# One layer step (SSD, short conv, stick-breaking attention) on one core: scores on two row groups, and work of the SSD stage moved between engines

## What was changed

- Attention: the scores of both heads are computed together, alternating between the two halves of the rows, first 896 columns a head in four banks, then 384 columns in two of these banks once the bias has been added to the first group. The softplus parts are cut at 896 rather than 640, and the order of ScalarE's and VectorE's work, and where `tails` and the halves of units stand, is rewritten.
- SSD: ScalarE makes xde (eight activations a tile) and copies the first chunk state to `hin`. VectorE makes only xd, and does it right after the states.
- VectorE's wait for the stored gates moves from ahead of the first tile to behind its heads.
- The squares of y are summed by DMAs that add, in place of GpSimd's copy and adds.

```diff
-SCORE_PARTS = (slice(640, SCORES), slice(0, 640))
+SCORE_PARTS = (slice(896, SCORES), slice(0, 896))
...
 # ScalarE, attention
                 softplus_log(0)
-                softplus_high(0)
+                softplus_high(0, 0)
                 round_unit(U_ATT + 6, up, DT)
+                softplus_high(0, 1)
+                softplus_log(1)
                 weights(0)
+                softplus_high(1, 0)
+                softplus_high(1, 1)
                 round_unit(U_ATT + 7, up, DT)
-                softplus_log(1)
-                softplus_high(1)
                 round_unit(U_ATT + 8, up, DT)
                 weights(1)
...
 # ScalarE, SSD
+            def weigh_states(t):
+                act.wait_ge(xd_ready.sem, xd_ready.now(0, t))
+                act.wait_ge(dt_end_made, 1)
+                act.wait_ge(states_ready.sem, states_ready.now(0, t - 1))
+                for c in range(CH):
+                    for e in range(2):
+                        at = P * c + HD * e
+                        last = nc.scalar.activation(xde[:, c, HD * e:HD * e + HD], ps[:, turned_bank(t), at:at + HD],
+                                                    ACT.Copy, scale=dt_end[:, c, 2 * t + e:2 * t + e + 1])
+                last.then_inc(xde_ready.sem, 1)
+
+            def copy_state(t):
+                act.wait_ge(states_ready.sem, states_ready.now(0, t))
+                act.wait_ge(y_summed.sem, y_summed.now(0, t - 1))
+                nc.scalar.activation(hin[:, 1, :], ps[:, 5, 0:P], ACT.Copy).then_inc(first_state, 1)
...
             decays(0, 0)
+            weigh_states(0)
             decays(0, 1)
             for t in range(SSD_T):
                 it, u = t // 2, U_SSD + 3 * (t // 2)
                 if t:
                     round_unit(u + (1, 3)[t % 2], 0, DT)
+                copy_state(t)
                 if t < SSD_T - 1:
                     decays(t + 1, 0)
...
                 if t % 2 == 0:
                     round_unit(u + 2, 0, DT)
+                if t < SSD_T - 1:
+                    weigh_states(t + 1)
...
 # VectorE, attention
                 take_z(0)
                 bias_z(0)
                 rest_unit(U_ATT + 5, up, DT)
+                bias_z(1)
                 softplus(0)
...
+                softplus_low(0, 0)
+                rest_unit(U_ATT + 6, up, DT)
+                softplus_low(0, 1)
+                log_beta(0)
+                take_rest(4, zs[:, ds(2 * t + 1, 1), :])
...
                 take_tail(0)
...
+                softplus(1)
+                softplus_low(1, 0)
+                softplus_low(1, 1)
                 mask_weights(0)
...
 # VectorE, SSD: tile_xd loses its second product
-                dve.wait_ge(states_ready.sem, states_ready.now(0, t - 1))
-                nc.vector.tensor_tensor(xde[:, :, :].rearrange("p c (h d) -> p c h d", h=2), turned,
-                                        dt_end[:, :, 2 * t:2 * t + 2].unsqueeze(3).broadcast_to([P, CH, 2, HD]),
                                         ALU.mult).then_inc(xd_ready.sem, 1)
 
             tile_xd(0)
             nc.vector.memset(hin[:, 0, :], 0.0)
-            gates_stored(dve, GATES - G_POST)
...
             def tile_states(t):
                 dve.wait_ge(states_ready.sem, states_ready.now(0, t))
+                dve.wait_ge(first_state, t + 1)
                 if t:
                     dve.wait_ge(hfin_written[0], 16 * t)
-                last = nc.vector.tensor_copy(hin[:, 1, :], ps[:, 5, 0:P])
...
                 tile_states(t)
+                if t < SSD_T - 1:
+                    tile_xd(t + 1)
                 if t % 2:
                     sc_unit(it, 1)
                     rest_unit(u + 3, 0, DT)
                 head(t, 0)
                 head(t, 1)
+                if t == 0:
+                    gates_stored(dve, GATES - G_POST)
                 if t % 2 == 0:
                     sc_unit(it, 0)
-                if t < SSD_T - 1:
-                    tile_xd(t + 1)
...
 # GpSimd
                 if t % GT == 0:
-                    nc.gpsimd.tensor_copy(total, ysq[:, t % 2, :]).then_inc(ysum_ready, 1)
+                    pool.dma_start(total, ysq[:, t % 2, :]).then_inc(ysum_ready, 16)
                 else:
-                    pool.wait_ge(ysum_ready, t)
-                    nc.gpsimd.tensor_tensor(total, total, ysq[:, t % 2, :], ALU.add).then_inc(ysum_ready, 1)
+                    pool.wait_ge(ysum_ready, 16 * t)
+                    pool.dma_start(total, ysq[:, t % 2, :], accum_op=ALU.add).then_inc(ysum_ready, 16)
...
 # TensorE, attention
-                def scores(e):
-                    pe.wait_ge(qk_normed.sem, qk_normed.now(t, 1))
+                def scores(part):
+                    if part == 0:
+                        pe.wait_ge(qk_normed.sem, qk_normed.now(t, 1))
+                    else:
+                        pe.wait_ge(z_biased.sem, z_biased.now(t, 1))
+                    for j, bank, at in (((0, 4, 0), (1, 6, 0)), ((3, 4, 0), (2, 4, 128)))[part]:
+                        for e in range(2):
+                            rows = slice(HD * e, HD * e + HD)
+                            mm = nc.tensor.matmul(ps[:, bank + e, at:at + SCORE_W[j]], kh[rows, P * j:P * j + P],
+                                                  qh[rows, P * j:NP], start=True, stop=True)
+                    mm.then_inc(scored.sem, 1)
...
                 scores(0)
-                unit(4)
+                unit(4, end=4)
+                scores(1)
+                unit(4, begin=4)
...
-                unit(5, end=4)
+                unit(5)
                 tails(0)
-                unit(5, begin=4)
-                scores(1)
                 unit(6)
-                unit(7, end=2)
                 tails(1)
-                unit(7, begin=2)
+                unit(7)
                 values()
...
 # TensorE, SSD: ahead of the states, and ahead of the y products
-                pe.wait_ge(xd_ready.sem, xd_ready.now(0, t))
+                pe.wait_ge(xde_ready.sem, xde_ready.now(0, t))
...
+                pe.wait_ge(xd_ready.sem, xd_ready.now(0, t))
                 pe.wait_ge(hin_ready.sem, hin_ready.now(0, t))
```

More of the change, by code:

```diff
@@ L395, in build @@
         first_tap = sem("first_tap")
+        dt_end_made = sem("dt_end_made")
+        xde_ready = signal("xde_ready", 2)
+        first_state = sem("first_state")
         sample_summed = sem("sample_summed")
@@ L738, in softplus_log @@
                     for n, part in enumerate(SCORE_PARTS):
-                        act.wait_ge(z_biased.sem, z_biased.now(t, 2 * e + n))
+                        act.wait_ge(z_biased.sem, z_biased.now(t, (2 + e, e)[n]))
                         link(nc.scalar.activation(lg[:, e, part], zb[:, e, part], ACT.Abs))
@@ L743, in softplus_log, with softplus_high @@
                                              ).then_inc(log_ready.sem, 1)
[L745 to L749, removed]
+                def softplus_high(e, n):
+                    part = SCORE_PARTS[n]
+                    act.wait_ge(sp_made.sem, sp_made.now(t, 2 * e + n))
+                    nc.scalar.activation(spl_hi[:, e, part], spl[:, e, part], ACT.Copy).then_inc(sp_hi_ready.sem, 1)
                 def weights(e):
@@ L873, in square_y @@
                 if t >= 2:
-                    act.wait_ge(ysum_ready, t - 1)
+                    act.wait_ge(ysum_ready, 16 * (t - 1))
                 nc.scalar.activation(ysq[:, t % 2, :], zs[:, t, 0:NP], ACT.Square).then_inc(ysq_ready, 1)
@@ L1056, in take_x, with bias_z @@
                     take(5 + j, xb[:, ds(3 * t + j, 1), 3:3 + T].rearrange("p o (a b) -> p (o a) b", a=2))
[L1058 to L1062, removed]
+                def bias_z(part):
+                    dve.wait_ge(scored.sem, scored.now(t, part))
+                    for e in range(2):
+                        bias = sb_bias[:, ds(2 * t + e, 1)]
+                        if part == 0:
+                            nc.vector.tensor_scalar(zb[:, e, 0:512], ps[:, 4 + e, :], bias, None, ALU.add)
+                            nc.vector.tensor_scalar(zb[:, e, 512:896], ps[:, 6 + e, 0:384], bias, None, ALU.add
+                                                    ).then_inc(z_biased.sem, 1)
+                        else:
+                            nc.vector.tensor_scalar(zb[:, e, 896:SCORES], ps[:, 4 + e, 0:384], bias, None, ALU.add
+                                                    ).then_inc(z_biased.sem, 1)
                 def mask_diagonal(buf, part):
@@ L1077, in softplus, with softplus_low, log_beta @@
                         mask_diagonal(spl[:, e, :], n).then_inc(sp_made.sem, 1)
[L1078 to L1081, removed]
+                def softplus_low(e, n):
+                    part = SCORE_PARTS[n]
+                    dve.wait_ge(sp_hi_ready.sem, sp_hi_ready.now(t, 2 * e + n))
+                    nc.vector.tensor_tensor(spl_lo[:, e, part], spl[:, e, part], spl_hi[:, e, part].bitcast(F32),
```

(49 more changed lines are left out.)

## What the kernel has to compute

```python
def stick_breaking_block(q, k, v, bias, q_start):
    z = jnp.einsum("bihd,bjhd->bhij", q, k) * (SB_HEAD_DIM ** -0.5)
    z = z + bias[None, :, None, None]
    mask = jnp.arange(tk)[None, :] < (q_start + jnp.arange(tq))[:, None]
    log_beta = jax.nn.log_sigmoid(z)
    log_keep = jnp.where(mask, jax.nn.log_sigmoid(-z), 0.0)
    log_tail = lax.cumsum(log_keep, axis=3, reverse=True) - log_keep
    weights = jnp.exp(jnp.where(mask, log_beta + log_tail, -jnp.inf))
    out = jnp.einsum("bhij,bjhd->bihd", weights, v)

def ssd_chunked(xh, dt, a, bm, cm):        # 4 chunks of 128 tokens, 16 heads of 64
    xd = xh * dt[..., None]
    ...
    y_diag = jnp.einsum("bclsg,bclsge,bcsgep->bclgep", cb, decay, xd)
    to_end = jnp.exp(cs[:, :, -1:] - cs)
    chunk_states = jnp.einsum("bclgn,bclge,bclgep->bcgepn", bc, to_end, xd)
    ...                                    # h = h * chunk_decay + chunk_state, over the chunks
    y_off = jnp.einsum("bclgn,bcgepn,bclge->bclgep", cc, h_in, jnp.exp(cs))
# then y * silu(z), and an rmsnorm over groups of 512 channels
```

## Where the time went without the edit

| what | value |
|---|---|
| time, median of 3 | 1459.49 us |
| the profiled execution's own time | 1456.16 us |
| its span | 1454.4 us |
| TensorE (PE) busy | 1425.9 us, 98% |
| VectorE (DVE) busy | 799.2 us, 55% |
| ScalarE (ACT) busy | 487.2 us, 33% |
| GpSimd (POOL) busy | 199.0 us, 14% |
| score products (L1696), busy by width 512, 384, 256, 128 | 9.0, 6.4, 4.7, 3.0 us |
| value products (L1723), busy by width 512, 384, 256, 128 | 4.3, 3.3, 2.4, 1.6 us |
| TensorE idle ahead of y products (L1887), released by gbuf | 7.4 us in 7 waits |
| TensorE idle ahead of tail products (L1706), released by spl_lo | 1.7 us in 4 waits |

### Its profile

The page is one execution under the profiler, slowest core; times in us unless marked ns, Lnnn a source line. Parts: engine busy times, 40 slices in busy tenths (PEclk is TensorE's granted clock), DMA queues, the critical chain, the costliest instruction groups (busy, mean ns, idle before and its releaser), DMA issues.

```text
span 1454.4 us, 28517 instructions
## 1 busy us (share of the span) xinstructions
PE 1425.9 (98%) x11704; PEld 1395.1 (96%) x11704; DVE 799.2 (55%) x983; ACT 487.2 (33%) x651; POOL 199.0 (14%) x195
## 2 busy tenths in 40 slices
PE   8999999999999999999999899999999999999999
PEld 8999999999999999999998788899999999999999
DVE  5444444333346557475887799775556654443222
ACT  5222222222243435352233644543332232222111
POOL 1000000000100000006700021110146750000000
PEclk9999999999999999999999899999999999999999
DMA  6332332333332313329957954565345552333232
GB/s 177 96 93 87 91 97 85 91 117 105 103 109 59 86 45 101 84 57 303 319 180 206 160 151 109 175 185 177 89 131 173 161 156 87 91 94 90 84 92 84
DMA packets 274776, 180.99 MB, mean 124 GB/s; under 512 B 13744, under 2 KB 253584, under 8 KB 274592
## 3 DMA queue, kind: packets, MB, share of 16 engines
q1 hardware_dynamic: 264512, 151.56, 36.9%
q0 software_dynamic: 6752, 22.27, 4.9%
q10 hardware_dynamic: 3456, 6.39, 1.2%
HBM read 162.42 MB, written 17.77 MB: 124 GB/s over the span
## 4 chain that ended last, share of the span: by engine, by line
PE 81%; DVE 10%; ACT 3%; issue 3%; SPq 2%; DMA 1%; DVEq 0%; ACTq 0%
PE ps L458 73%; PE ps L1917 2%; DVE w_lo L437 2%; PE ps L1696 1%; PE ps L1706 1%; PE ps L1712 1%; DMA stage<-in_w_in 1%; ACT w_hi L432 1%; SPq L556 1%; DVE hin L1308 1%; DVE gbuf L1320 1%; PE ps L1723 1%; DVE ysm L1333 1%; DVE csb L1317 1%; DVE state L1332 1%
## 5 line engine op out<-in xcount | busy, mean ns | idle before, releaser
L458 PE MATMUL ps<-xg_hi,w_hi 128*128 128x260 f32 x2512 | 513.8, 286 | 3.5 <-DVE w_lo L437 2.0
L458 PE MATMUL ps<-xg_hi,w_lo 128*128 128x260 f32 x2512 | 506.3, 283 | 0.0
L458 PE MATMUL ps<-xg_lo,w_hi 128*128 128x260 f32 x2512 | 505.7, 283 | 0.0
L437 DVE TENSOR_TENSOR w_lo<-stage,w_hi 128x1024 fp32r<-128x1024 f32 (+1 forms) x229 | 299.3, 1307 | 254.1 <-ACT w_hi L432 249.1
L458 PEld LDWEIGHTS ps<-xg_hi,w_hi 128*128 128x128 f32 x2512 | 388.1, 189 | 9.8 <-issue 5.6
L458 PEld LDWEIGHTS ps<-xg_hi,w_lo 128*128 128x128 f32 x2512 | 387.6, 189 | 0.0
L458 PEld LDWEIGHTS ps<-xg_lo,w_hi 128*128 128x128 f32 x2512 | 387.1, 189 | 0.0
L432 ACT ACTIVATE w_hi<-stage 128x1024 fp32r<-128x1024 f32 (+1 forms) x229 | 237.7, 1038 | 347.6 <-PE ps L458 272.3
L458 PE MATMUL ps<-hid_hi,w_hi 128*128 128x260 f32 x704 | 141.9, 283 | 0.0
L458 PE MATMUL ps<-hid_hi,w_lo 128*128 128x260 f32 x704 | 141.5, 282 | 0.0
L458 PE MATMUL ps<-hid_lo,w_hi 128*128 128x260 f32 x704 | 141.3, 282 | 0.0
(11 more groups left out here) (301 smaller groups left out, 1464.4 us busy)
## 6 DMA issues: line engine op xcount, KB each, us to landing
stage<-in_w_in SPq DMA_DIRECT2D x69, 512.0 KB, 5.0
stage<-in_ffn_w_gate SPq DMA_DIRECT2D x44, 512.0 KB, 3.8
stage<-in_ffn_w_up SPq DMA_DIRECT2D x44, 512.0 KB, 3.8
stage<-in_ffn_w_down SPq DMA_DIRECT2D x32, 448.0 KB, 3.8
stage<-in_ffn_w_down SPq DMA_DIRECT2D x16, 512.0 KB, 4.0
pages<-in_cache_sb_k SPq DMA_DIRECT2D x32, 256.0 KB, 4.5
pages<-in_cache_sb_v SPq DMA_DIRECT2D x32, 256.0 KB, 3.8
gates<-gates_kept POOLq DMA_DIRECT2D x24, 260.0 KB, 4.0
```

Of the source, the lines that this page charges most:

```text
L437: nc.vector.tensor_tensor(low(u0)[:, 0:kt, :], stage[:, s, 0:kt, :], high(u0)[:, 0:kt, :].bitcast(F32), ALU.subtract).then_inc(unit_split, 1)
L458: mm = nc.tensor.matmul(out[:, h, :], wt[:, k, :], v[:, h * HALF:(h + 1) * HALF], start=start and k == 0 and n == 0, stop=stop and k == kt ...
```

## Forecast, written ahead of the run

TensorE was taken to set the time almost everywhere, with VectorE the limit in the steady SSD tiles. From 1459.5 us, -6 (attention), -4.5 (SSD start) and -5 (SSD steady) gave 1444 us, range 1436 to 1453.

## Timing with the edit

Run time went down by 1.1%.

The kernel after took 1442.91 us (median of 4 runs, 1440.33 to 1445.31) against 1458.38 us beside it (4 runs, 1456.86 to 1459.98): a ratio of 0.9892, 95% interval 0.9871 to 0.9912. The profiled execution of it took 1445.31 us with a span of 1443.3 us.

A forecast was written before the change was run, and what follows sets the result against it.

The forecast's parts named there:

- Attention, forecast -6 us: Attention scores: alternating the two heads on row halves saves about 9 us, less 3 us back as waits: -6 us.
- 9 us from the rows: Attention scores: if row groups overlap as column groups do, about 9 us of 23.1 us busy go.
- the 3 us taken back for waits: Attention loop: ScalarE's longer chain ahead of the tails, larger 896-wide part last, returns 3 us as waits.
- Start of the SSD stage, forecast -4.5 us: First SSD tiles: moved gates wait starts state products some 5.5 us earlier; VectorE's late heads return 1 to 3 us: -4.5 us.
- Steady SSD tiles, forecast -5 us: Later SSD tiles: VectorE, the limit, sheds 6.7 us of xde and first-state copy; xd adds 0.7 us latency a tile: -5 us.
- The adding DMA, forecast under 1 us: SSD stage: the y sums leaving GpSimd are worth under 1 us.

## Looking back

### Why the total was right and its terms were not

The prediction was 1444 us, range 1436 to 1453, faster; measured were 1442.91 us, 15.5 us less than before. The sum forecast -6 us for attention and -9.5 us for the SSD stage (the stage of the mixing layer that takes two heads, a tile, a turn). The profiles show -10.4 and -2.7 us; the other 2.4 us of the medians are within what the unchanged rest varied. That the total fits is luck: attention gave more than forecast, and SSD less.

**The main cause is that the score products of the two heads run side by side on the two halves of TensorE's rows.** They were busy 23.1 us before and 12.1 us after, and the attention loop went from 250.0 to 239.6 us. With one small piece of other work put between the two heads, the rest unchanged, the scores were busy 24.1 us, the loop took 255.8 us, and the kernel took 1457.6 us, 0.9997 of the time before (interval 0.9978 to 1.0017). As that loop is 5.8 us longer than it was before the change, a part of this loss belongs to the interruption; what the overlap itself saved is 8.6 us, from the start of each score pass to the start of the product behind it (18.8 us before, 10.2 after). The Trainium skill has this in "TensorE: Matmul & The Clock Gate", section "The mechanism": products on different row groups overlap. The trace agrees, with the 23.1 and 12.1 us.

**Attention, forecast -6 us, measured -10.4 us.** The prediction carried the halving over from the value products, which overlap on column halves, and got 9 us from the rows; that step held, at 8.6 us of TensorE's time. The step that failed is the 3 us taken back for waits, on the thought that ScalarE's longer chain ahead of the tails (the products that sum softplus along the keys) would be late. After the change the profile shows no wait of TensorE's products for another engine in the whole loop, and the waits for the softplus parts that it had before (1.7 us) are gone too. The 8.6 and the 1.7 us make up the loop's gain. The chain did get longer, but so did what TensorE does before it needs the result: between the first scores and the tails stand two whole units of a projection (48 products each), where before stood one and a half. That this half unit (24 products some 0.12 us apart, 2.9 us) is what covered the chain is read from the order of the program and was not tried alone. The slack is not large: with the piece of work put between the two heads 1.7 us of waits for the softplus parts came back.

**Start of the SSD stage, forecast -4.5 us, at the end worth nothing.** The forecast was that the first chunk states no longer wait for VectorE once its wait for the stored gates moves. Up to the y products of tile 0 it held: they came 5.2 us sooner after the first transpose of x, and 8.1 us sooner with xde, xd and the copy of the first state left to VectorE as before, so that part of the change cost 2.9 us here, which the sum did not have. The step that failed is that a gain at tile 0 stays. Tile 1 may not overwrite the last state of tile 0 before its store has landed, and that store stood in the sync engine's queue behind 11 us of issues of small-packet stores. ScalarE, too, waited 6.2 us for a weight tile from that queue before it could copy tile 1's state. In the kernel after VectorE waited 4.9 us for the store, TensorE idled 4.88 us, and then ran some 7 us at a granted clock of 0.65, which cost 2.4 us more. The Trainium skill ("TensorE: Matmul & The Clock Gate", section "Why this matters for your kernels") warns that idle gaps between bursts of products lower the throughput behind them; the trace agrees, with 0.69 us for four products that take 0.44 us else. The y products of tile 1 came 31.2 us after the first transpose before and 30.6 us after. With the gates wait put back in its old place the kernel took 1442.45 us against 1442.91 us. With the small-packet stores moved behind tiles 1 to 4 the wait at tile 1 fell to 0.98 us, but a wait of 2.92 us came up at tile 3, and the kernel took 1444.5 us. The limit was one of the queue and what lies in it, and the prediction had looked only at the engines.

**Steady SSD tiles, forecast -5 us, measured about -2.8 us.** The reading that VectorE sets the pace was right in this much, that it was busy 92 of 94 us. The failed step is that taking 1.0 us of work a tile from it (xde and the copy of the first state, now on ScalarE) shortens the tile by nearly that. VectorE lost 1.9 us for two tiles (two xde of 0.68, two copies of 0.29), but two tiles take 25.5 us instead of 26.2. The rest is idle: at each odd tile VectorE now waits 1.0 us or more for the chunk state, copied by ScalarE. VectorE has run ahead of TensorE, while TensorE waits 1.0 us for gbuf (the decay factors) in the same two tiles; each waits for the other once in a turn. So work taken from the busiest engine helps only up to the loop of dependences through both; that this loop sets the new pace is read from the waits and was not tried alone. From the y products of tile 1 to those of tile 7 it took 78.6 us with xde and the copy back on VectorE, and 75.8 us in the two runs with both on ScalarE and full clock behind tile 1 (with the gates wait put back, and with work put between the heads). The kernel before took 79.9 us, the kernel after 77.9 us, with the slow stretch behind its stall in it. The total with both back on VectorE, 1447.4 us, has an interval too wide to size them.

**The adding DMA, forecast under 1 us and left out of the sum, was mis-sized.** With the sums of y squared back on GpSimd the kernel took 1449.3 us and the SSD stage 128.8 instead of 122.4 us, of which about 1 us is a longer stall at tile 1. The prediction read the profile before, in which only one of VectorE's products that form the decay factors was stretched by a GpSimd add, as the price of the adds. In the new order three of them were stretched from 0.69 to 1.8 us, each ending about 0.55 us after the add ahead of it, and these products are what TensorE's y products wait for. The Trainium skill, page "SBUF — State Buffer", section "Summary: rules for kernel authors", says that a VectorE operation with two SBUF inputs and a GpSimd operation reading SBUF exclude each other, the second blocking until the first is done; the trace agrees, with the stretched products and the 0.55 us. So this part keeps the others from costing time: without it the SSD stage was 3.7 us longer than before (128.8 against 125.1).

Open: the SSD stage moved by some 2 us between executions of kernels that have the same code in it (122.4 and 123.3 us, and 120.2 us in the run with work put between the heads of the scores), with the stall at tile 1 between 2.6 and 6.4 us; why the stall varies is not known. How much of a stage's 2.7 us belongs to which part is known only through the steady pace. The 15.5 us of the medians stand against 13.1 us of the two stages, and the unchanged last stretch alone varied between 527 and 532 us.

### What to carry to other kernels

Put products that use only half of the rows beside those that use the other half: here 18.8 us became 10.2 us, and the two need not alternate one by one, they need only be at hand together. Before moving a wait ahead of the first turn of a pipeline, follow the second turn through the queues: a store that frees a buffer and lay behind small-packet stores gave the time back here, and the idle gap cost another 2.4 us at the lower clock. Work moved to another engine can gain in the steady turns (2.8 us) and cost in the first (2.9 us). And price an operation on GpSimd by what it does to VectorE in the new order, not in the old one.

### What the runs showed of the hardware

- Products on the two row halves started some 13 ns apart even where a product of the first half stands between them in the program; in that order all eight records of a score pass took as long as with strict alternation (4.5 us busy at width 512 in both). The Trainium skill, "TensorE: Matmul & The Clock Gate", section "The mechanism", has weight loads pulled ahead on row groups that do not conflict but products in strict order; in the trace here the product of width 512 on the other rows went ahead too, 13 ns behind the first, and the measurement decides.
- Eight activations of 128 x 64 with a scale from a column took 1.73 us in all on ScalarE, against 0.68 us for the one VectorE product that they replace; in the steady tiles that was cheap, at tile 0 the y products came 2.9 us later with this work and the copy of the first state on ScalarE.
- The stores of conv states cost the queue far more than their bytes say. That of 96 KB took 5.12 us to issue and landed 12.6 us after, where a weight tile of 512 KB landed in 8.2 us (median). Put between other tiles it took 0.55 us to issue, but the weight load behind it took 4.44 us: at both places the time was lost by what stands behind it.
